# Low parts of the state-space outputs: a subtraction on VectorE, or a second transpose with a product on TensorE and an eviction on ScalarE

### What does this kernel compute?

```python
bu_r = jnp.einsum('btgh,gph->btgp', uf, bbr)          # 64 groups of 16 channels, 64 states
bu_i = jnp.einsum('btgh,gph->btgp', uf, bbi)
...
_, _, sr, si = lax.associative_scan(_ssm_combine, (a_r, a_i, xr, xi))
...
y = (jnp.einsum('btgp,ghp->btgh', sr, c_re.astype(f32))
     - jnp.einsum('btgp,ghp->btgh', si, c_im.astype(f32))
     + d_skip.astype(f32).reshape(SSM_GROUPS, SSM_GROUP) * uf)
y = y.reshape(nb, t, D_MODEL).astype(u.dtype)
g = jax.nn.gelu(y)
out = (g @ w_glu_a) * jax.nn.sigmoid(g @ w_glu_b)
```

### What was edited?

The low part is no longer a subtraction on VectorE. TensorE first writes the transpose of the tile into GT and adds the product of minus the identity with `hhi` to it (`turn_low`, after the outputs of the slot); ScalarE copies GT into `hlo`, after the slot's gelu. The next transpose waits for that copy. VectorE makes the negative identity once.

```diff
+                if turned_tile(n):
+                    act.wait_ge(low_turned, n - 2)
+                    act.copy(tile_view(m.hlo, n - 3), GT.rearrange("p (t c) -> p t c", c=NCK)).then_inc(lo_out, 1)
...
                 if n > 3:
                     pe.wait_ge(lo_out, n - 3)
+                else:
+                    pe.wait_ge(negative_ready, 1)
                 for t in range(ST):
                     q = pe.transpose(GT[:, t * P:(t + 1) * P], gy[:, i % 2, half * ST + t, :], m.ident[:])
                 q.then_inc(g_turned, 1)
+
+            def turn_low(n):
+
+                i, half = turned_tile(n)
+                pe.wait_ge(g_hi, n - 2)
+                for t in range(ST):
+                    out = GT[:, t * P:(t + 1) * P]
+                    pe.matmul(out, gy[:, i % 2, half * ST + t, :], m.ident[:], is_transpose=True, start=True, stop=False)
+                    q = pe.matmul(out, negative[:], tile_view(m.hhi, n - 3)[:, t], start=False, stop=True)
+                q.then_inc(low_turned, 1)
...
                 if 1 <= n <= HALVES:
                     outputs(n - 1)
+                if turned_tile(n):
+                    turn_low(n)
...
-            def low_part(j):
-
-                v.wait_ge(g_hi, j + 1)
-                hi = tile_view(m.hhi, j).bitcast(F32)
-                tt(tile_view(m.hlo, j), GT.rearrange("p (t c) -> p t c", c=NCK), hi, ALU.subtract).then_inc(lo_out, 1)
...
+            v.tensor_scalar(negative[:], m.ident[:], -1.0, None, ALU.mult).then_inc(negative_ready, 1)
...
             for n in range(HALVES):
-                if n >= 4:
-                    low_part(n - 4)
                 scan(n)
                 if n + 2 < HALVES:
                     generate(n + 2)
-            for j in range(HALVES - 4, HALVES):
-                low_part(j)
```

More of the change, by code:

```diff
@@ L613, in ssm_block @@
         ec, es = rot[:, :, 0], rot[:, :, 1]
-        sign = sb("sign", [P, 1])
+        sign, negative = sb("sign", [P, 1]), sb("negative", [P, P], F32R)
         xs, xm, before = sb("xs", [P, HG, NCK]), sb("xm", [P, HG, NCK]), sb("before", [P, 2, HG, NCK + 1])
@@ L629, in ssm_block @@
             S("u_out"), S("w_out"), S("kb"), S("gelu"), S("g_hi"), S("xx_out"))
-        gs_out, lo_out = S("gs_out"), S("lo_out")
+        gs_out, lo_out, low_turned, negative_ready = S("gs_out"), S("lo_out"), S("low_turned"), S("negative")
         gen, z_used, pq_ready, state_kept, ss_ready, st_copied = (
@@ L769, in _ @@
                     if i >= 2 and s == 0:
-                        act.wait_ge(g_turned, 2 * (i - 1))
+                        act.wait_ge(low_turned, 2 * (i - 1))
                     half = slice(s * HG * GC, (s + 1) * HG * GC)
```

### What did one profiled run look like?

How to read it: one execution, slowest core, us unless ns; L and a number is a source line. 1 busy time by engine, 2 the same in 40 slices (tenths; PEclk the granted TensorE clock), 3 DMA queues, 4 the chain that set the end, 5 groups by cost and what they waited for, 6 DMA issues and landing times. The chain is left out here.

```text
span 1842.9 us, 26441 instructions; the slowest of 8 cores (1822.2 to 1842.9 us)
## 1 busy us (share of the span) xinstructions
PE 1642.1 (89%) x11323; PEld 1518.7 (82%) x11323; DVE 744.8 (40%) x1360; ACT 414.4 (22%) x643; POOL 501.4 (27%) x340
## 2 busy tenths in 40 slices
PE   4836777869999799999999999999989999777997
PEld 1614555669999699999999999999979999566997
DVE  7467899832113652223232323232374111462102
ACT  1113233322113521212222121212152000151100
POOL 3361131111332442333333333333431021320000
PEclk9768889879999899999999999999999999797998
DMA  8338999952110111111111111111111021428970
GB/s 230 102 108 213 256 263 266 270 152 62 46 47 23 46 47 46 46 47 46 47 47 46 47 46 46 47 51 56 44 46 47 23 85 58 118 92 249 304 247 12
DMA packets 141143, 187.75 MB, mean 102 GB/s; under 512 B 7233, under 2 KB 97729, under 8 KB 141028
## 3 DMA queue, kind: packets, MB, share of 16 engines
q1 hardware_dynamic: 122148, 170.99, 30.5%
q10 hardware_dynamic: 16496, 7.87, 2.2%
q0 software_dynamic: 2384, 7.21, 1.3%
HBM read 171.72 MB, written 1.72 MB: 94 GB/s over the span
## 5 line engine op out<-in xcount | busy, mean ns | idle before, releaser
L1057 PE MATMUL ps<-hhi,first_whi 128*128 128x344 f32 x1344 | 436.2, 325 | 12.1 <-DVE first_wlo L1042 8.2
L1058 PE MATMUL ps<-hhi,first_wlo 128*128 128x344 f32 x1344 | 431.6, 321 | 0.0
L1059 PE MATMUL ps<-hlo,first_whi 128*128 128x344 f32 x1344 | 431.6, 321 | 0.0
L1057 PEld LDWEIGHTS ps<-hhi,first_whi 128*128 128x128 f32 x1344 | 255.2, 190 | 14.7 <-DVE first_wlo L1042 8.5
L1058 PEld LDWEIGHTS ps<-hhi,first_wlo 128*128 128x128 f32 x1344 | 254.8, 190 | 1.2 <-issue 0.7
L1059 PEld LDWEIGHTS ps<-hlo,first_whi 128*128 128x128 f32 x1344 | 254.8, 190 | 0.0
L1057 PE MATMUL ps<-kk,first_whi 128*128 128x344 f32 x768 | 247.1, 322 | 1.7 <-POOL first_wlo L1042 1.1
L1059 PE MATMUL ps<-kk,first_whi 128*128 128x344 f32 x768 | 245.5, 320 | 0.0
L1058 PE MATMUL ps<-kk,first_wlo 128*128 128x344 f32 x768 | 244.4, 318 | 0.0
L1042 POOL TENSOR_TENSOR first_wlo<-first_wraw,first_whi 128x2048 fp32r<-128x2048 f32 x26 | 120.3, 4625 | 251.1 <-ACT first_whi L1036 251.1
L1520 DVE SCALAR_TENSOR_TENSOR pair<-ps,pair 128x344 f32<-128x344 f32 x96 | 49.6, 517 | 292.3 <-ACT pair L1427 290.9
(11 more groups left out here) (462 smaller groups left out, 2359.7 us busy)
## 6 DMA issues: line engine op xcount, KB each, us to landing
ring<-w_ada_in SPq DMA_DIRECT2D x45, 1024.0 KB, 12.5
e_raw<-mlp_w_in SPq DMA_DIRECT2D x32, 1024.0 KB, 14.6
wraw<-mlp_w_in SPq DMA_DIRECT2D x16, 1024.0 KB, 5.3
first_wraw<-mlp_w_in SPq DMA_DIRECT2D x16, 1024.0 KB
r_rot<-both SPq DMA_DIRECT2D x32, 256.0 KB, 4.9
ring<-w_ada_kv_in SPq DMA_DIRECT2D x8, 1024.0 KB, 10.4
first_wraw<-w_kv_in SPq DMA_DIRECT2D x6, 1024.0 KB
r_tz<-r_low ACTq DMA_DIRECT2D x64, 64.0 KB, 7.3
```

Source lines behind the costliest of these rows:

```text
L1057: pe.matmul(out, lhs[0], rhs[0], start=first, stop=False)
L1058: pe.matmul(out, lhs[1], rhs[0], start=False, stop=False)
L1059: return pe.matmul(out, lhs[0], rhs[1], start=False, stop=last)
```

### How fast was the old version?

| | before |
|---|---|
| median of three runs | 1851.13 us |
| profiled execution, its own time | 1845.14 us |
| span of the slowest core, and of the others | 1842.9 us (1822.2 to 1842.9) |
| TensorE matmul busy over the span | 1642.1 us (89%) |
| VectorE busy | 744.8 us (40%) |
| ScalarE busy | 414.4 us (22%) |
| GpSimd busy | 501.4 us (27%) |
| state-space part | from about 116 to 392 us of the span |

### Did it help?

About level: a run takes 0.49% more time than it did.

The changed kernel takes 1862.38 us (median of 20 runs) against 1855.08 us for the kernel before (median of 20). The ratio is 1.0049, with a 95% interval of 1.0030 to 1.0067: slower by 0.5%, about 9 us. The profiled executions show a larger difference than the medians: spans of 1860.5 and 1842.9 us.

The account below looks back on a forecast made before the run. From 116 to 392 us VectorE's chain, TensorE's slot and 1 MB weight transfers were taken to set the pace in turns. Loop minus 3 us, tail plus 2 to 3 us, a little for TensorE's relieved waits: 1849 us, range 1841 to 1857.

Parts of the forecast that it names:

- that pays for what it adds to TensorE: In the loop: some 11 us of ended TensorE waits for the subtraction cover about 13 us of added TensorE operations.
- VectorE's gain: In the loop: of twelve subtractions of 1.09 us removed, about 5 us on the path, about 2 us given back.
- The tail: After the loop: a second transpose with product and a copy lengthen the last tiles' chain, plus 2 to 3 us.
- the turn of a tile: In the tail: some 0.9 us more for each of the last two or three tiles, 1.4 us behind the last outputs.
- The named way to the other side: TensorE paces the short halves, its added 1.1 us shows in about eight; with the tail the time is 1858 us.

### Why was the prediction wrong?

The forecast was 1849 us, within 0.5% of before, and the kernel takes 1862.38 us against 1855.08 us (ratio 1.0049, interval 1.0030 to 1.0067), outside the range of 1841 to 1857 us. The forecast started from 1851.13 us, the median of three runs; with the measured ratio that gives 1860.2 us, still outside.

The sum was made by stages: a loop over 16 halves, in which long ones, beside GpSimd's table work, alternate with short ones, and a tail behind the last scan.

**Main cause.** The eight operations that the change puts on TensorE for each tile stand ahead of the modulation steps and the states, in a loop that is paced, in part, by 1 MB weight transfers into a ring of three buffers. There they cost time that the relief of VectorE does not pay. With the eight operations left out, and all else of the change kept, the ratio to the kernel before was 0.9984 (0.9931 to 1.0037). The mean span of the eight cores was then 1838.0 us, as before the change (1838.3 us on the same chip), and with the operations 1848.6 us; the next part of the program began at 397.6 us, mean of eight cores, against 413.2 and 406.4 us in two profiles of the changed kernel. Put into the kernel before, whose VectorE still did the subtraction, they moved that start from 393.6 to 408.1 us, in one execution. With the transfers cut to a quarter they were hidden in the halves: short halves took 11.9 us, where the kernel before with the same cut took 12.7 us.

**The failed step: "that pays for what it adds to TensorE".** The prediction set 11 us of vanished waits for the subtraction against 13 us of added work. The work was sized rightly: the eight operations took 1.1 us. The waits did vanish (14.7 us to 3.0 us, mean of the cores). But their end bought no time: TensorE's waits for the ring rose from 28.6 to 36.7 us (33.0 us in the second profile), and to 37.0 us with the eight operations left out, when a pair of halves took the same 32.1 us as before. The added work then came on top. It was hidden in the long halves, 16.8 us with and without it, and showed in the six short ones, 16.9 and 16.1 us with it and 15.4 us without: 1.1 us each in the mean of the two profiles, 7 us in all. A wait that ends in another wait is no budget. A long wait for the ring can also be paid a second time: after idling 5.61 us TensorE, at full clock before, ran at a mean granted clock of 0.57, and eight products took 1.93 us in place of 1.07 us.

**VectorE's gain: the size was right, but it didn't stay.** About 5 us was forecast from the long halves, and these fell from 17.6 to 16.8 us, six times 0.8 or some 5 us. Of that 2 us were to be given back, because a faster loop meets the transfers more often. The kernel without the eight operations gave back all of it within each pair: 16.8 + 15.4 us against 17.6 + 14.5 us, 32.1 us both. With small transfers the gain stayed in the halves, and the last scan began at 331.5 us in place of 335.8 us.

**The tail: right mechanism, too small.** Forecast were 2 to 3 us; from the last scan to the next part it took 32.6 us in place of 27.9 us, 4.7 us more. Without the eight operations it took 30.2 us, so about half is the second trip through ScalarE and half is TensorE's. The term that was too small is the turn of a tile, 0.9 us more by forecast: the last one took 3.02 us before and 4.14 to 4.65 us after, depending on the core. The eight operations took 1.10 us in the loop and 1.60 us for the last tile, where the granted clock of the slowest core was 0.50.

**Left out of the sum.** The interval between the last two scans grew by 2.4 us, in the mean of the two profiles. Before, the first of the two scans began 1.4 us after its states were ready, since VectorE was late; after, 0.05 us. So 1.3 us is VectorE's gain given back, and the rest is TensorE's slot from one set of states to the next, 12.5 us before, 13.5 and 13.7 us after. Without the eight operations the interval took 13.4 us too, but there TensorE waited 1.6 us for the ring in it, against 0.6 and 0.8 us with them. The first scan began 1.6 to 2.0 us later, which the kernel without the eight operations did not show (131.2 us against 131.1 us before); it differs between executions, and no run explains it.

**The named way to the other side came nearest.** It had TensorE pacing the short halves, the added 1.1 us showing in about eight of them, and 1858 us. The 1.1 us did show, in six of them. What it lacked is that VectorE's gain of 0.8 us per long half comes back in the short ones as well: together they grew by 1.6 to 2.4 us each.

**The sum.** With the mean of the two profiles of the changed kernel: long halves 6 x (-0.75) = -4.5 us, short halves 6 x 2.0 = +12 us, last interval +2.4 us, tail +4.7 us, first scan +1.8 us, and from the first to the third scan nothing: +16 us, as the starts of the next part say (409.8 - 393.6). The medians differ by less, 7 to 9 us, since the profile of the kernel before was of an execution faster than most (1845.14 us against a median of 1855.08 us of its 20 runs). Its eight cores' mean span was 1834.5 us where two other sets of executions had 1837.2 and 1838.3 us on average; over all undisturbed executions the mean span grew by 10 to 11 us.

**What stays open.** Why the ring takes back what VectorE gives is argued in part: a modulation step done later frees its buffer later, so its next load is issued later. SyncE, which issues the loads in order, waited 64.5 us for freed buffers before (150 to 370 us, mean of the cores), 77.8 and 74.3 us in the two profiles of the changed kernel, 69.3 us without the eight operations and 72.7 us with them in the kernel before. Its waits for VectorE's scans, which stand in the same queue, stayed (74.7 us; 75.1 and 76.0 us). That fits, but no run separates this from the transfers' own rate. Whether a short half loses more than the operations' own 1.1 us by the clock can't be told either: the two profiles say 1.5 and 0.7 us. Moving the same operations behind the states brought the short halves to 15.1 us, which fits, and the start of the next part to 398.0 us; but this kernel's time was 1.0103 (1.0020 to 1.0186) of the kernel before, with two cores of one die slow after the part that was changed, so no gain in time is shown.

### What carries over to other kernels?

Before you pay for added work with an engine's idle time, ask what that idle time is waiting out: time spent waiting for one thing while a transfer lands is not free, and removing the wait only shows the transfer. Relief of an engine in the halves that it paces is given back in the halves paced by something else unless that has slack too; here the kernels with small transfers showed which limit held. Whether such work should stand behind the steps that free the ring's buffers is worth a trial of its own: here that made the short halves shorter (15.1 us against 16.1 and 16.9 us), but not the kernel faster.

### What did the runs show of the hardware?

The eight cores run one program and yet reach the same point of it 17 to 24 us apart (382.9 to 400.0 us before, and 397.6 to 421.2 us in the second profile after). With the ring's transfers cut to a quarter the spread fell to 7 us in the kernel before (360.8 to 367.7 us) and 10 us in the changed one (358.8 to 368.9 us), so most of it comes with the transfers. The slowest core sets the time, so a change in a transfer-paced stage is better read from all eight cores than from the one on the page.
